# A PEER decoder block: the first expert row's number straight from the two best indices, both index lists looked up in one pass, and the first head's scores in halves

**Profile.** The page is one execution under the profiler, slowest core; times in us unless marked ns, Lnnn a source line. Parts: engine busy times, 40 slices in busy tenths (PEclk is TensorE's granted clock), DMA queues, the critical chain, the costliest instruction groups (busy, mean ns, idle before and its releaser), DMA issues.

```text
span 790.9 us, 6495 instructions; the slowest of 8 cores (787.4 to 790.9 us)
## 1 busy us (share of the span) xinstructions
PE 630.4 (80%) x2196; PEld 321.3 (41%) x2196; DVE 505.4 (64%) x1069; ACT 173.2 (22%) x399; POOL 173.3 (22%) x167
## 2 busy tenths in 40 slices
PE   3799998999999999999667686686764857648665
PEld 3745654444444476546443332333322323213221
DVE  6516765999997554224694674946749567585444
ACT  1327513101021376403120110201102010010002
POOL 0100000000000112000615334153341533515400
PEclk9999999999999999999889999899997997979999
DMA  8999474215914630187799999999999999999994
GB/s 262 330 340 320 163 266 159 106 54 188 308 61 141 206 107 1 54 266 266 246 335 341 341 341 328 341 340 347 326 340 338 341 339 336 336 336 337 341 340 150
DMA packets 28691, 206.09 MB, mean 261 GB/s; under 512 B 3697, under 2 KB 3697, under 8 KB 7153
## 3 DMA queue, kind: packets, MB, share of 16 engines
q0 software_dynamic: 21312, 153.63, 56.9%
q1 hardware_dynamic: 7344, 52.04, 20.0%
q10 hardware_dynamic: 2, 0.02, 0.0%
HBM read 205.14 MB, written 0.52 MB: 260 GB/s over the span
## 4 chain that ended last, share of the span: by engine, by line
PE 51%; DMA 29%; DVE 11%; issue 4%; ACT 3%; POOL 1%; SPq 0%; DVEq 0%; ACTq 0%
DMA kv_room<-in_experts,eid 12%; PE ps L706 12%; DMA h_room<-in_experts,eid 11%; PE ps L415 7%; PE ps L517 7%; PE ps L386 6%; PE ps L439 3%; DMA ring<-in_w_ada_cols 3%; DMA ada_room<-in_experts,eid 3%; PE ps L613 2%; PE ps L636 2%; PE ps L525 1%; PE ps L463 1%; PE ps L498 1%; PE ps L528 1%
## 5 line engine op out<-in xcount | busy, mean ns | idle before, releaser
L706 PE MATMUL ps<-kv_room,h_room 128*128 128x512 f32 x232 | 114.4, 627 | 46.2 <-DVE h_room L1282 46.2
L706 PE MATMUL ps<-h_room 128*128 128x512 f32 x192 | 100.3, 662 | 61.3 <-DVE h_room L1282 61.3
L1289 DVE CUSTOM_DVE_ANT_0 kv_room<-kv_room,later 128x1024 f32<-128x1024 f32 x58 | 71.0, 1225 | 60.1 <-DMA kv_room<-in_experts,eid 59.9
L939 ACT ACTIVATE h_room<-h_room 128x1 f32<-128x1 f32 x128 | 26.0, 203 | 306.0 <-DVE h_room L1289 306.0
L1289 DVE CUSTOM_DVE_ANT_0 h_room<-h_room,later 128x1024 f32<-128x1024 f32 x48 | 58.8, 1225 | 51.9 <-DMA h_room<-in_experts,eid 51.8
L706 PEld LDWEIGHTS ps<-kv_room,h_room 128*128 128x128 f32 x232 | 43.0, 197 | 115.3 <-DVE h_room L1282 74.5
L1349 POOL DMA_INDIRECT kv_room<-in_experts,eid x58 | 69.2, 1194 | 88.6 <-PE ps L706 85.4
L1349 POOL DMA_INDIRECT h_room<-in_experts,eid x48 | 54.2, 1130 | 153.7 <-PE ps L706 101.9
L706 PEld LDWEIGHTS ps<-h_room 128*128 128x128 f32 x192 | 37.2, 208 | 120.5 <-DVE h_room L1282 85.1
L1055 DVE SCALAR_TENSOR_TENSOR ada_row<-ada_room,small_sb,ada_row 128x512 f32<-128x512 f32 x64 | 48.1, 752 | 14.4 <-DMA ada_room<-in_w_ada_rest 12.0
L1306 POOL DMA_DIRECT2D ada_room<-in_w_ada_rest x16 | 8.7, 545 | 221.3 <-DVE ada_row L1055 160.3
(11 more groups left out here) (212 smaller groups left out, 812.2 us busy)
## 6 DMA issues: line engine op xcount, KB each, us to landing
ada_room<-in_w_ada_rest POOLq DMA_DIRECT2D x16, 1024.0 KB, 6.0
ring<-in_w_gate SPq DMA_DIRECT2D x4, 2048.0 KB, 11.8
ring<-in_w_ada_cols SPq DMA_DIRECT2D x3, 2048.0 KB, 18.5
ring<-in_w_query SPq DMA_DIRECT2D x3, 2048.0 KB, 12.9
h_room<-in_xT SPq DMA_DIRECT2D x16, 256.0 KB, 18.2
ring<-in_w_up SPq DMA_DIRECT2D x2, 2048.0 KB, 12.9
ring<-in_w_out SPq DMA_DIRECT2D x2, 2048.0 KB, 9.9
ring<-in_w_qix SPq DMA_DIRECT2D x2, 1024.0 KB, 25.3
```

Source lines behind the costliest of these rows:

```text
L706: last = pe.matmul(bank(half), diag[j % DIAGS], rows[j % ROWBUFS][:, D + half * HALF:D + (half + 1) * HALF], start=(j == 0), stop=(j == NP ...
L939: act.activation(gelus[:, j:j + 1], dots[:, j:j + 1], ACT.Gelu).then_inc(sem("gelu_done"), 1)
L1289: dve.tensor_tensor_reduce(in_row, in_row, h2, 1.0, 0.0, ALU.mult, ALU.add, dots[:, j:j + 1]).then_inc(sem("dot_done"), 1)
```

**Starting point.**

| | us |
|---|---|
| time before, median of 3 | 820.36 (819.49 to 821.71) |
| span of the profiled execution, slowest core | 790.9 |
| spans of the eight cores | 787.4 to 790.9 |
| VectorE busy / TensorE busy | 505.4 / 630.4 |

**Computes.**

```python
def peer_ffn(h, w_query, sub_keys, expert_in, expert_out):
    ...
    q = (xt @ w_query).reshape(n_tok, PEER_HEADS, 2, PEER_QDIM // 2)
    s = jnp.einsum('nhpd,hpkd->nhpk', q, sub_keys).astype(jnp.float32)
    sv, si = lax.top_k(s, PEER_TOPK)
    cand = (sv[:, :, 0, :, None] + sv[:, :, 1, None, :]).reshape(n_tok, PEER_HEADS, PEER_TOPK * PEER_TOPK)
    cid = (si[:, :, 0, :, None] * PEER_NKEYS + si[:, :, 1, None, :]).reshape(n_tok, PEER_HEADS, PEER_TOPK * PEER_TOPK)
    top_s, top_p = lax.top_k(cand, PEER_TOPK)
    eid = jnp.take_along_axis(cid, top_p, axis=-1)
    g = jax.nn.softmax(top_s, axis=-1)
    ...
        a = jnp.einsum('cd,chkd->chk', xc, expert_in[ec])
        act = gc.astype(xc.dtype) * jax.nn.gelu(a, approximate=False)
        return jnp.einsum('chk,chkd->cd', act, expert_out[ec])
```

**Change tried.** The query projection and the scores of the first head (c = 0) are made per half: each half in a PSUM bank of its own, each copied by ScalarE by itself. The maxima of the first half are taken as soon as its scores are there. The row number of the first pick is computed from the best index of each half directly (the best pair is the pair of the two bests), ahead of the pair sums (`best_row`), and the first gather waits for it alone. `pick_rows` then makes picks 1 to 7 for the first head, and for every head it looks up both index lists in one pass: three operations over a tile twice as large, in place of six.

```diff
@@ -223,10 +223,11 @@
     r_work = route_tile(2 * HPC * NK).rearrange("p (r k) -> p r k", r=2 * HPC)
     cand_room = route_tile(HPC * PK * PK)
     c_work = route_tile(HPC * PK * PK).rearrange("p (h c) -> p h c", h=HPC)
-    hot = route_tile(HPC * PK * PK).rearrange("p (h a b) -> p h a b", h=HPC, a=PK)
+    hot = route_tile(2 * PK * PK).rearrange("p (b k w) -> p b k w", b=2, k=PK)
     val = route_tile(2 * HPC * PK).rearrange("p (h b k) -> p h b k", h=HPC, b=2)
     idxf = route_tile(2 * HPC * PK).rearrange("p (h b k) -> p h b k", h=HPC, b=2)
-    topv, es, ex, e1, e2 = (route_tile(HPC * PK).rearrange("p (h k) -> p h k", h=HPC) for _ in range(5))
+    topv, es, ex = (route_tile(HPC * PK).rearrange("p (h k) -> p h k", h=HPC) for _ in range(3))
+    e12 = route_tile(2 * PK).rearrange("p (b k) -> p b k", b=2)
     partf = route_tile(2 * HPC * PK).rearrange("p (b h k) -> p b h k", b=2, h=HPC)
     tot = route_tile(2 * HPC).rearrange("p (n h a) -> p n h a", n=2, a=1)
     idx_v = idx[:].rearrange("p (h b k) -> p h b k", h=HPC, b=2)
@@ -248,7 +249,7 @@
         if C_UP <= i < C_UP + 2:
             return sem("up_half_done"), 2 * (i - C_UP + 1)
         if i >= C_QUERY:
-            return sem("qp_done"), (i - C_QUERY + 1) * HALF // (2 * HPC * P)
+            return sem("qp_done"), (i - C_QUERY + 1) * HALF // (2 * HPC * P) + 1
         return {C_OUT + 1: (sem("y_half_done"), 2), C_SMALL: (sem("small_done"), NT), C_KSB: (sem("ksb_done"), 4), C_VSB: (sem("vsb_done"), NT),
                 C_LAST_GATE: (sem("gate_done"), 4)}[i]
 
@@ -662,29 +663,36 @@
                     ring_wait(pe, C_QUERY + n)
                     w = ring[(C_QUERY + n) % RING][:].rearrange("p (k f) -> p k f", k=KC)
                     if c:
-                        pe.wait_ge(sem("qpT_ready"), c)
+                        pe.wait_ge(sem("qpT_ready"), c + 1)
                     for r in range(2 * HPC):
                         for k in range(KC):
                             if c == 0 and r == 0 and k % 4 == 0:
                                 pe.wait_ge(sem("h2T_ready"), k // 4 + 1)
-                            last = pe.matmul(ps[:, 4, r * P:(r + 1) * P], w[:, k, at + r * P:at + (r + 1) * P], h2T[:, k, :],
+                            last = pe.matmul(ps[:, 5 if c == 0 and r else 4, r * P:(r + 1) * P],
+                                             w[:, k, at + r * P:at + (r + 1) * P], h2T[:, k, :],
                                              start=(k == 0), stop=(k == KC - 1))
-                    last.then_inc(sem("qp_done"), 1)
-                    pe.wait_ge(sem("qpT_ready"), c + 1)
+                        if c == 0 or r:
+                            last.then_inc(sem("qp_done"), 1)
+                    if c:
+                        pe.wait_ge(sem("qpT_ready"), c + 2)
                     qT = qT_peer
                 else:
                     pe.wait_ge(sem("last_qT_ready"), 1)
                     qT = last_qT[:, (c - LAST_HEADS) * QC:(c - LAST_HEADS + 1) * QC]
                 if c:
-                    pe.wait_ge(sem("s_ready"), c)
+                    pe.wait_ge(sem("s_ready"), c + 1)
                 for r in range(2 * HPC):
-                    last = pe.matmul(ps[:, 6, r * P:(r + 1) * P], qT[:, r * P:(r + 1) * P], keysT[:, c * 2 * HPC + r, :],
-                                     start=True, stop=True)
-                last.then_inc(sem("s_done"), 1)
+                    if c == 0:
+                        pe.wait_ge(sem("qpT_ready"), r + 1)
+                    last = pe.matmul(ps[:, 7 if c == 0 and r else 6, r * P:(r + 1) * P], qT[:, r * P:(r + 1) * P],
+                                     keysT[:, c * 2 * HPC + r, :], start=True, stop=True)
+                    if c == 0 or r:
+                        last.then_inc(sem("s_done"), 1)
 
             def last_queries():
 
                 pe.wait_ge(sem("last_query_in"), 16)
+                pe.wait_ge(sem("qpT_ready"), 2)
                 w = last_query.rearrange("p (k f) -> p k f", k=KC)
                 for r in range(HALF // P):
                     for k in range(KC):
@@ -920,14 +928,19 @@
             def keep_scores(c):
 
                 if c < LAST_HEADS:
-                    act.wait_ge(sem("qp_done"), c + 1)
+                    act.wait_ge(sem("qp_done"), c + 2)
                     if c:
-                        act.wait_ge(sem("s_done"), c)
+                        act.wait_ge(sem("s_done"), c + 1)
                     act.copy(qT_peer, ps[:, 4, 0:2 * HPC * P]).then_inc(sem("qpT_ready"), 1)
-                act.wait_ge(sem("s_done"), c + 1)
+                act.wait_ge(sem("s_done"), c + 2)
                 act.copy(s_all[:, c].rearrange("p r k -> p (r k)"), ps[:, 6, 0:2 * HPC * P]).then_inc(sem("s_ready"), 1)
 
-            keep_scores(0)
+            for r in range(2):
+                act.wait_ge(sem("qp_done"), r + 1)
+                act.copy(qT_peer[:, r * P:(r + 1) * P], ps[:, 4 + r, r * P:(r + 1) * P]).then_inc(sem("qpT_ready"), 1)
+            for r in range(2):
+                act.wait_ge(sem("s_done"), r + 1)
+                act.copy(s_all[:, 0, r, :], ps[:, 6 + r, r * P:(r + 1) * P]).then_inc(sem("s_ready"), 1)
             act.wait_ge(sem("last_q_done"), 1)
             act.copy(last_qT, bank(5)).then_inc(sem("last_qT_ready"), 1)
             for c in range(1, SCORES_FIRST):
@@ -1216,26 +1229,33 @@
                         order.mark(ins)
                     order.wait()
 
+            def best_row(c):
+
+                at = c * HPC * PK
+                dve.scalar_tensor_tensor(eid[:, at:at + 1], idxf[:, 0, 0, 0:1], float(NK), idxf[:, 0, 1, 0:1], ALU.mult,
+                                         ALU.add).then_inc(sem("best_row_ready"), 1)
+
             def pick_rows(c, first, n, width):
 
                 at, sub = slice(first, first + n), slice(0, width)
-                box = [P, HPC, n, width]
+                box = [P, 2, n, width]
                 order.mark(dve.tensor_scalar(part_v[:, 0, :, at], topp_v[:, :, at], width.bit_length() - 1, None, ALU.logical_shift_right))
                 order(dve.tensor_scalar(part_v[:, 1, :, at], topp_v[:, :, at], width - 1, None, ALU.bitwise_and))
                 order(dve.tensor_copy(partf[:, :, :, at], part_v[:, :, :, at]))
-                for b, dst in ((0, e1), (1, e2)):
-
-                    order(dve.tensor_tensor(hot[:, :, at, sub], partf[:, b, :, at].unsqueeze(3).broadcast_to(box),
-                                            consts["iota16"][:, sub].unsqueeze(1).unsqueeze(1).broadcast_to(box), ALU.is_equal))
-                    order(dve.tensor_tensor(hot[:, :, at, sub], hot[:, :, at, sub],
-                                            idxf[:, :, b, sub].unsqueeze(2).broadcast_to(box), ALU.mult))
-                    order(dve.tensor_reduce(dst[:, :, at], hot[:, :, at, sub], AX.X, ALU.add))
-                dve.scalar_tensor_tensor(eid[:, c * HPC * PK + first:c * HPC * PK + first + n].rearrange("p (h k) -> p h k", h=HPC),
-                                         e1[:, :, at], float(NK), e2[:, :, at], ALU.mult, ALU.add).then_inc(sem("eid_ready"), 1)
-
-            def best_pairs(width):
+                order(dve.tensor_tensor(hot[:, :, at, sub], partf[:, :, 0, at].unsqueeze(3).broadcast_to(box),
+                                        consts["iota16"][:, sub].unsqueeze(1).unsqueeze(1).broadcast_to(box), ALU.is_equal))
+                order(dve.tensor_tensor(hot[:, :, at, sub], hot[:, :, at, sub],
+                                        idxf[:, 0, :, sub].unsqueeze(2).broadcast_to(box), ALU.mult))
+                order(dve.tensor_reduce(e12[:, :, at], hot[:, :, at, sub], AX.X, ALU.add))
+                to = c * HPC * PK + first
+                dve.scalar_tensor_tensor(eid[:, to:to + n], e12[:, 0, at], float(NK), e12[:, 1, at], ALU.mult,
+                                         ALU.add).then_inc(sem("eid_ready"), 1)
+
+            def best_pairs(width, first_of=None):
 
                 order(dve.tensor_copy(idxf[:, :, :, 0:width], idx_v[:, :, :, 0:width]))
+                if first_of is not None:
+                    best_row(first_of)
                 box = [P, HPC, width, width]
                 grid = cand_room[:, 0:HPC * width * width].rearrange("p (h a b) -> p h a b", h=HPC, a=width)
                 order(dve.tensor_tensor(grid, val[:, :, 0, 0:width].unsqueeze(3).broadcast_to(box),
@@ -1249,11 +1269,18 @@
 
                 lists = (2 * HPC, lambda r: s_all[:, c, r, :], lambda r: r_work[:, r, :], lambda r: val[:, r // 2, r % 2, :],
                          lambda r: idx_v[:, r // 2, r % 2, :])
-                dve.wait_ge(sem("s_ready"), c + 1)
-                best16(*lists, range(2))
                 if c == 0:
-                    best_pairs(PK // 2)
-                    pick_rows(c, 0, PK // 2, PK // 2)
+                    dve.wait_ge(sem("s_ready"), 1)
+                    order.mark(dve.max(val[:, 0, 0, 0:8], s_all[:, c, 0, :]))
+                    dve.wait_ge(sem("s_ready"), 2)
```

(10 more changed lines are left out.)

**Forecast.** DMA was taken to bound the last half: the end is the gather stream's start plus its length. 2.9 us and 0.4 to 0.6 us put the first gather 3.4 us earlier, the stream about 3.3 us: 817.1 us, range 815.9 to 818.9.

**After the run.** The edit hardly moved the run time (-0.37%).

| | before | with the change |
|---|---|---|
| time, median of 7 in alternation | 820.82 us | 817.57 us |
| ratio | | 0.9963 (95% interval 0.9948 to 0.9977) |

The kernel is 3.25 us faster (0.37% by the ratio). A later comparison with 10 runs of the changed kernel, on a chip where the kernel before takes about the same time, gave 816.91 against 820.69 us, ratio 0.9944 (0.9917 to 0.9971). The times are medians over all runs, while a ratio leaves out the runs in which four of the eight cores were over 1% slower than the others at a lower TensorE clock; in the later comparison that leaves 4 runs of the change and 3 of the kernel before.

The account below looks back on a forecast made before the run.

Parts of the forecast that it names:

- What bounds the kernel: Last half: DMA engines set the time, 128 picks at 3.1 us each; the end is the stream's start plus its length.
- The row number without the pair sums: Ahead of the first gather: one operation follows the cast, so the row number is there at 373.8, 2.9 us earlier.
- The scores by halves: First head: half of the score and query copies and one maximum leave the path, 0.4 to 0.6 us more.
- The second gather: Its row number at about 375.8 instead of 378.21: 2.4 us earlier and 2.3 us behind the first gather.
- The hole between the first two gathers: Start of the DMA stream: the first row's 3.1 us cover the wait, no hole opens, the stream moves about 3.3 us.
- the stream would stretch when started earlier: Gather stream: something shared or buffers coming free bound it; 820.8 us, no faster; chance of within 0.3% 0.29.
- the split would put waits on PE and ScalarE that eat the gain: First head's scores by halves: added waits cancel the gain; 820.8 us, no faster; chance of within 0.3% 0.29.

Follow-up runs that it names:

- the second chip: Chip of four follow-up kernels, each an edit of the changed kernel: no row alone, scores in one piece, look-ups doubled, first gather later; kernel before 792.49 us there.

**Why the prediction was right, and where it was off.**

**The main cause.** The kernel became 3.25 us faster (817.57 against 820.82 us) because its first gather starts 3.64 us earlier, and the 128 gathers behind it are a DMA-bound stream whose length the change hardly touches. The start: from the first query product to the first gather it was 10.27 us and is 6.63 us. The length: with the DMA share at 0.99, it took 402.5 and 402.6 us from the first gather to the last dot product both when the gather started at 6.63 us and when it was held back to 12.94 us; that delay of 6.3 us made the kernel 6.0 us slower.

**What bounds the kernel: right.** The prediction took the end to be the start of the gathers plus their length, one row at 3.1 us of DMA. Doubling the look-ups of the seven later heads, 14.5 us more of VectorE work, left the time at 789.45 us where the kernel before took 792.49, so 3.04 us of gain stayed.

**The row number without the pair sums: right.** Predicted 2.9 us earlier, by taking the operations between the cast and the row number off the path. With the scores made in one piece the first gather starts at 7.38 us after the first query product instead of 10.27: 2.89 us. This part alone carries most of the gain: with it and without the split, the kernel took 789.24 us against 792.49.

**The scores by halves: right in kind, too small in size.** 0.4 to 0.6 us were estimated, 0.75 us measured (7.38 against 6.63). The last score copy ends 4.96 us after the first query product instead of 5.45, which is 0.49 us. Of these, 0.20 us are the two last copies (0.27 us each instead of 0.37), and 0.24 us is the time from the last query copy to the last score copy (0.57 instead of 0.81 us), as only one half's scores are then left to multiply; this second part the prediction did not name. The rest is 0.26 us: the search for the indices starts 0.36 us after the score copy instead of 0.62, as only one maximum is left to do. In the time of the slowest core 0.75 us is too small to be seen; the mean span of the cores is 0.5 us shorter with the split (785.7 against 786.2 us).

**The second gather: right place, loose sum.** The prediction had it 2.4 us earlier than before and 2.3 us behind the first. It came 2.52 us earlier and 2.39 us behind. Its own terms, though (look-ups shorter by 0.58 us, scores 0.5 us earlier, one operation of 0.2 us added), put the row numbers at 375.8 us on the scale of the kernel before and the gather 0.28 us behind them, 2.1 us earlier than 378.21. The measured place is reached because the scores came 0.75 us earlier and the added operation put the next one off by only 0.08 us.

**The hole between the first two gathers: put at nearly nothing, measured at 0.6 to 0.9 us.** The prediction argued that one row keeps the DMA engines busy for 3.1 us, so that a second gather 2.3 us behind leaves no hole, and that the stream moves by 3.3 of the 3.4 us. The mean span of the cores fell by less than the head start: by 2.8 us for 3.64 us (788.5 to 785.7 us, look-ups doubled) and by 2.3 us for 2.89 us (to 786.2 us, scores in one piece). On another chip the unaltered change gave 2.7 us for 3.64 us (789.9 to 787.2 us). Where the first gather waited for the row numbers of all eight picks and the second followed 1.3 us behind, 0.5 of 0.73 us arrived. So a row gathered alone costs 0.6 to 0.9 us of its head start, each of these figures being good to about 0.2 us on the second chip and 0.4 us on the other. Between 3 and 8 us after the start of the first gather the DMA share was 0.89 to 0.95 in the change and 0.92 to 0.99 before (one core of each), which accounts for about 0.2 us of it. With the second gather 4.85 us behind, the share fell to 0.35 for 3 us and the end came another 0.8 to 1.6 us later, about the 1.7 us that the 3.1 us leave uncovered.

By the Trainium skill (page "DMA: Bandwidth & Descriptors", section "Anatomy of one DMA — SWDGE (gpsimd) path") one DMA takes about 2.0 us of fixed time, most of it for the completion, plus its bytes at 436 GB/s. For one row of 1.05 MB that is an estimate of 4.4 us. The trace with the second gather held back has about 5 us from the start on GpSimd until the DMA share fell, of which 1.00 us is GpSimd's own instruction. In the full stream a row takes 3.1 us, so the fixed part is not paid again for each row.

**Luck in the number.** The prediction was 817.1 us and the time 817.57 us. Two errors of opposite sign stand behind this: the head start was 3.64 us and not 3.4, and the loss at the hole was 0.6 to 0.9 us and not 0.1.

**The rivals.** That the stream would stretch when started earlier did not happen: with the first row alone in both, the length was the same at 6.63 and at 12.94 us. That the split would put waits on PE and ScalarE that eat the gain did not either: it moved the first gather forward.

**What stays open.** The dip in the DMA share explains only a part of the 0.6 to 0.9 us; where the rest goes is not shown. In the two traces of the unaltered change the stream is 1.1 us longer than in the kernels on the second chip. That is not a cost of the change, as the cores of the kernel before also take 1.4 us longer on the chip of the later trace (789.9 against 788.5 us); why, is not known.

**What to carry to other kernels.**

Where a long stretch is bound by DMA and the DMA engines stand empty ahead of it, the end moves nearly one for one with the first transfer: look for the shortest chain of work that yields one address, issue that transfer alone, and work out the others while it runs. The second transfer should follow well before the first one's data are in: here one row takes 3.1 us of DMA, a second gather 2.4 us behind it already went with a loss of 0.6 to 0.9 us, and one 4.85 us behind cost another 0.8 to 1.6 us. Work on an engine that runs beside the full DMA engines cost nothing measurable when it was made larger by 14.5 us, so making it cheaper gives nothing there.

**What the hardware showed unexpectedly.**

- In one execution of the changed kernel the mixer ran at a mean granted TensorE clock of 0.98 on core 4 and of 0.83 on core 0 (40 to 235 us), and the spans were 789.4 and 814.9 us. Between the traces of the two kernels this moved everything behind the mixer by 26.3 us, eight times the effect that was studied. Two traces could be compared only from an event behind that stretch.
- GpSimd started an indirect gather 0.28 us after the row numbers were written when it had one wait to pass, and 0.85 us after when it had two. That one more wait is the cause was not tried by itself.
- The first indirect gathers of 1.05 MB keep GpSimd 0.93 to 1.01 us each, and the next can start 1.2 to 1.3 us after it, against 3.1 us of DMA: once started, GpSimd gets ahead of the DMA engines at once.
- Look-up operations in one pass over a tile twice as large take 0.69 us where two of 0.42 us stood: the pass over 128x512 costs 1.6 times that over 128x256.
